# Undoing paired half-bank products in the state space branch, with the copies and taps around them rescheduled

**Trace summary.** How to read it: one execution, slowest core, us unless ns; L and a number is a source line. 1 busy time by engine, 2 the same in 40 slices (tenths; PEclk the granted TensorE clock), 3 DMA queues, 4 the chain that set the end, 5 groups by cost and what they waited for, 6 DMA issues and landing times.

```text
span 672.4 us, 9687 instructions
## 1 busy us (share of the span) xinstructions
PE 625.1 (93%) x3573; PEld 440.4 (65%) x3573; DVE 538.3 (80%) x996; ACT 310.3 (46%) x542; POOL 68.4 (10%) x81
## 2 busy tenths in 40 slices
PE   3789899999999999998999899999999898989997
PEld 1368675535455788877887687464655686768885
DVE  2769979998767978989966828999786999986663
ACT  1665372334355345454446636323654453345531
POOL 2100140025000000000001800102400000010000
PEclk9989989999999899999999999999999899999999
DMA  8993626886680746555554336586343255555531
GB/s 275 347 300 103 228 81 188 276 276 233 190 257 19 242 146 177 176 158 183 156 154 129 125 109 238 186 291 177 97 126 93 71 183 160 183 156 162 183 104 62
DMA packets 67306, 117.66 MB, mean 175 GB/s; under 512 B 11052, under 2 KB 15484, under 8 KB 67260
## 3 DMA queue, kind: packets, MB, share of 16 engines
q1 hardware_dynamic: 65316, 115.89, 54.9%
q10 hardware_dynamic: 1944, 1.16, 0.7%
HBM read 112.51 MB, written 1.38 MB: 169 GB/s over the span
## 4 chain that ended last, share of the span: by engine, by line
PE 67%; DVE 20%; ACT 3%; issue 3%; SPq 3%; DMA 2%; POOL 1%; ACTq 0%; POOLq 0%; DVEq 0%
PE proj L815 23%; PE proj L843 9%; PE proj L845 9%; PE proj L844 9%; DVE raw_split L1512 5%; DVE cvacc L1615 4%; PE side L830 4%; PE side L973 2%; PE long L785 2%; PE side L1016 2%; PE side L987 1%; DVE qkt L1512 1%; PE proj L785 1%; SPq L722 1%; PE side L1070 1%
## 5 line engine op out<-in xcount | busy, mean ns | idle before, releaser
L815 PE MATMUL proj<-raw,hT 128*128 128x512 f32 (+1 forms) x320 | 131.7, 558 | 0.0
L1615 DVE SCALAR_TENSOR_TENSOR cvacc<-cvpad,taps,cvacc 128x256 f32<-128x256 f32 x240 | 100.5, 485 | 0.1
L815 PEld LDWEIGHTS proj<-raw,hT 128*128 128x128 f32 x320 | 58.3, 190 | 58.9 <-issue 57.1
L1214 ACT ACTIVATE wide_split<-raw 128x1024 fp32r<-128x1024 f32 x56 | 58.7, 1059 | 62.3 <-PE proj L845 62.3
L844 PE MATMUL proj<-raw_split,H_split 128*128 128x512 f32 x192 | 75.9, 395 | 0.0
L1512 DVE TENSOR_TENSOR raw_split<-raw,wide_split 128x1024 fp32r<-128x1024 f32 x56 | 67.6, 1220 | 10.1 <-ACT wide_split L1214 9.4
L843 PE MATMUL proj<-wide_split,H_split 128*128 128x512 f32 x144 | 58.8, 408 | 7.6 <-DVE raw_split L1512 7.4
L845 PE MATMUL proj<-wide_split,H_split 128*128 128x512 f32 x144 | 57.4, 398 | 0.0
L1214 ACT ACTIVATE utok_split<-raw 128x1024 fp32r<-128x1024 f32 x28 | 29.6, 1057 | 34.8 <-PE proj L845 34.8
L1512 DVE TENSOR_TENSOR raw_split<-raw,utok_split 128x1024 fp32r<-128x1024 f32 x28 | 34.2, 1221 | 10.7 <-ACT utok_split L1214 10.6
L844 PEld LDWEIGHTS proj<-raw_split,H_split 128*128 128x128 f32 x192 | 36.9, 192 | 7.4
(11 more groups left out here) (263 smaller groups left out, 1304.7 us busy)
## 6 DMA issues: line engine op xcount, KB each, us to landing
raw<-in_w_in SPq DMA_DIRECT2D x104, 512.0 KB, 4.3
raw<-in_w_ada SPq DMA_DIRECT2D x48, 512.0 KB, 5.0
raw<-in_w_out SPq DMA_DIRECT2D x16, 512.0 KB, 3.8
raw<-in_w_ssm_glu SPq DMA_DIRECT2D x8, 512.0 KB, 4.0
raw<-in_w_ssm_out SPq DMA_DIRECT2D x8, 512.0 KB, 4.4
raw<-in_w_attn_out SPq DMA_DIRECT2D x8, 512.0 KB, 3.8
raw<-in_w_conv_out SPq DMA_DIRECT2D x8, 512.0 KB, 3.8
raw<-in_w_in SPq DMA_DIRECT2D x8, 256.0 KB, 3.8
```

The costliest lines, as they stand in the source:

```text
L815: m = T.matmul(proj.bank((l, u, s))[:, 0:n], lhs[:, s, kt, :], w[:, i, :], start=(kt == 0), stop=last)
L1214: S.activation(piece_room[m], piece_raw(m), ACT.Copy).then_inc(piece_hi, 1)
L1615: m = V.scalar_tensor_tensor(acc, src, taps[:, t, j:j + 1], acc, ALU.mult, ALU.add)
```

**Old kernel.**

| | us |
|---|---|
| median of 3 runs | 673.66 (673.35 to 674.24) |
| profiled execution, its own time | 674.24 |
| its span in the profile | 672.4 |
| TensorE matmuls busy | 625.1 (93%) |
| VectorE busy | 538.3 (80%) |
| ScalarE busy | 310.3 (46%) |
| GpSimd busy | 68.4 (10%) |
| granted TensorE clock, mean | 0.989 |

**Computes.**

```python
def _layer(x, mods, lp, angles, ctx_k, ctx_v, init_re, init_im):
    h = _rmsnorm(x, lp['norm_g']) * (1.0 + scale) + shift
    z = h @ lp['w_in']
    conv_in, conv_gate, ssm_in, ssm_gate, q, k, v, attn_gate, merge = jnp.split(z, cuts, axis=-1)
    ya = _conformer_conv(conv_in, ...)
    br_a = (ya * jax.nn.silu(conv_gate)) @ lp['w_conv_out']
    yb, fin_re, fin_im = _s5_bidirectional(ssm_in, ...)
    ...
    br_b = (yb * jax.nn.silu(ssm_gate)) @ lp['w_ssm_out']
    ...
    o = _blocked_attention(q, k_all, v_all)
    br_c = (o * jax.nn.silu(attn_gate)) @ lp['w_attn_out']
    g_a, g_b, g_c = jnp.split(jax.nn.sigmoid(merge), N_BRANCH, axis=-1)
    mixed = g_a * br_a + g_b * br_b + g_c * br_c
    x = x + gate * (mixed @ lp['w_out'])

def _s5_bidirectional(u, ...):      # per direction: 32 groups of 16 channels, 64 complex states
    bu = jnp.einsum('blgc,gpc->blgp', uc, b_bar)
    _, hs = lax.associative_scan(_ssm_combine, (a, bu), axis=1, reverse=rev)
    y = y + jnp.einsum('blgp,gcp->blgc', hs, c_mat).real
```

**Patch.**

- `K`: one bank takes four groups, all on partitions 0 to 47, and there are eight banks' worth instead of four.
- `Y`: one bank takes eight consecutive groups, all on partitions 0 to 63.
- The states go through two buffers, not four: the copies of quarters 0 and 1 stand in `HY`, those of 2 and 3 in `Y`, each after the product that read its buffer.
- The stages around `K` are in another order, the sums of squares of q and k are taken together, and the second half of `K` comes after the unit `sg`.
- The 20 Toeplitz DMAs are issued by SyncE behind the weight loads of the unit `ag`, not by ScalarE.
- The taps: 26 and 14 in the zone before `Y` (16 and 4 before), 19 in `Y` (8 before), 12 and 18 in each of two later portions (18 and 24 before).

```diff
-TAPS_IN_ZONE = (16, 4)
-TAPS_IN_Y = 8
+TAPS_IN_ZONE = (26, 14)
+TAPS_IN_Y = (8, 5, 6)
...
-CONV_B = (18, 24)
+CONV_B = (12, 18)
...
-            + [("UT",), ("S",), ("cp",), ("bz", 0), ("convT", 0), ("convT", 1), ("unit", "q"), ("sumsq", "q"), ("K", 0), ("unit", "kv"), ("bz", 1),
-               ("adaE", l, 2), ("sumsq", "kv"), ("K", 1), ("unit", "sg"), ("scan", 0, NCHUNK),
-               ("HY",), ("unit", "ag")] + nxt("adaE", n, 0)
+            + [("UT",), ("S",), ("cp",), ("bz", 0), ("convT", 0), ("convT", 1), ("unit", "q"), ("unit", "kv"), ("adaE", l, 2),
+               ("K", 0), ("sumsq", 0), ("sumsq", 1), ("unit", "sg"), ("bz", 1), ("K", 1), ("scan", 0, NCHUNK), ("HY",),
+               ("unit", "ag")] + nxt("adaE", n, 0)
...
@@ SyncE
-                    side.filled(sp, ("Y", l - 1, 3))
+                    sp.wait_ge(bbar_done, l)
...
+                if stg == ("unit", "ag"):
+                    toeplitz(sp, l)
@@ TensorE
-                    for i in range(2 * half, 2 * half + 2):
+                    for i in range(4 * half, 4 * half + 4):
                         key = ("K", l, i)
                         side.claim(pe, key)
                         for b in range(4):
+                            g = 4 * i + b
                             for r in range(2):
-                                for a in range(2):
-                                    g = 8 * i + 4 * a + b
-                                    m = T.matmul(side.bank(key)[64 * a:64 * a + 48, 80 * b:80 * b + 80], bz[:, r, g % 16, :],
-                                                 CP[:, r, :, g, :], start=(r == 0), stop=(r == 1))
+                                m = T.matmul(side.bank(key)[0:48, 80 * b:80 * b + 80], bz[:, r, g % 16, :],
+                                             CP[:, r, :, g, :], start=(r == 0), stop=(r == 1))
...
-                        for i in range(4):
-                            gs = [4 * q + i, G // 2 + 4 * q + i]
-                            out = [side.bank(key)[64 * a:64 * a + 64, 64 * i:64 * i + 64] for a in range(2)]
-                            for a in range(2):
-                                T.matmul(out[a], Uz[:, gs[a], :], M[:, :, gs[a] // 2, :], start=True, stop=False)
+                        for gi in range(8):
+                            g = 8 * q + gi
+                            o = side.bank(key)[0:64, 64 * gi:64 * gi + 64]
+                            T.matmul(o, Uz[:, g, :], M[:, :, g // 2, :], start=True, stop=False)
                             for r in range(2):
-                                for a in range(2):
-                                    m = T.matmul(out[a], states[q][:, 4 * a + i, r, :, :].rearrange("p s k -> p (s k)"),
-                                                 CP[:, r, 1:L + 1, gs[a], :], start=False, stop=(r == 1))
+                                m = T.matmul(o, HY[:, q % 2, gi, r, :, :].rearrange("p s k -> p (s k)"),
+                                             CP[:, r, 1:L + 1, g, :], start=False, stop=(r == 1))
@@ ScalarE
-                    if stg[1] == 1:
-                        toeplitz(act, l)
...
-                    for q in range(4):
+                    for q in range(2):
                         states_fwd(q)
                 elif k == "Y":
-                    for q in range(4):
...
+                    for q in range(4 + 1):
+                        if 2 <= q < 4:
+                            side.filled(act, ("Y", l, q - 2))
+                            states_fwd(q)
+                        if q >= 1:
+                            key = ("Y", l, q - 1)
+                            side.filled(act, key)
+                            dst = U64.rearrange("p j (g c) -> p g j c", g=G)[:, 8 * (q - 1):8 * q, :, :]
+                            S.activation(dst, side.bank(key)[0:64, :].rearrange("p (g j c) -> p g j c", g=8, j=L),
+                                         ACT.Copy).then_inc(side.freed(key), 1)
@@ VectorE
-                    dve.wait_ge(cp_done, 2 * (l + 1))
-                    for q in range(4):
+                    for q in range(2):
                         states_bwd(q)
...
                 elif k == "Y":
-                    for _ in range(TAPS_IN_Y):
-                        conv_tap(*taps_left.pop(0))
+                    for q in range(2, 5):
+                        for _ in range(TAPS_IN_Y[q - 2]):
+                            conv_tap(*taps_left.pop(0))
+                        if q < 4:
+                            side.filled(dve, ("Y", l, q - 2))
+                            states_bwd(q)
```

More of the change, by code:

```diff
@@ L192, in side_uses @@
     if k == "K":
-        return [(("K", l, 2 * stage[1] + i), 1) for i in range(2)]
+        return [(("K", l, 4 * stage[1] + i), 1) for i in range(4)]
     if k == "att":
@@ L321, in build @@
         Ug = HY[0:NS * NCHUNK].rearrange("p a g r s k -> p (a g r s k)")
-        states = [HY[:, 0], HY[:, 1]] + [t[:, :].rearrange("p (g r s k) -> p g r s k", g=8, r=2, s=NS) for t in (tA, tB)]
         geT = HYf[:, 0, :].rearrange("p (s t q) -> p s t q", s=NS, t=WT)
@@ L618, in toeplitz @@
         def toeplitz(eng, l):
-            for i in range(1, 4):
+            for i in range(5, 8):
                 side.drained(eng, ("K", l, i))
@@ L1190, in states_fwd @@
             def states_fwd(q):
-                S.activation(states[q][0:64].rearrange("p (b g) r s k -> p b (g r s) k", b=2),
-                             H[0:64, 0:NCHUNK, :].rearrange("p k (b x) -> p b x k", b=2)[:, :, 16 * q:16 * q + 16, :],
+                S.activation(HY[0:64, q % 2].rearrange("p g r s k -> p (g r s) k"),
+                             H[0:64, 0:NCHUNK, 32 * q:32 * q + 32].rearrange("p k x -> p x k"),
                              ACT.Copy).then_inc(hy_fwd, 1)
@@ L1336, in _ @@
                 elif k == "sumsq":
[L1337 to L1344, removed]
+                    s = stg[1]
+                    proj.drained(act, (l, "q", s))
+                    proj.drained(act, (l, "kv", s))
+                    for i in range(HEADS + KV):
+                        h = i // 2 + 4 * (i % 2) if i < HEADS else i
+                        m = S.activation(sq_out[:, s, HD * i:HD * i + HD], qk[:, s, HD * i:HD * i + HD], ACT.Square,
+                                         accum_out=qst[:, s, 0, h:h + 1])
+                    m.then_inc(qk_sq, 1)
                 elif k == "comb":
@@ L1400, in _ @@
                 elif k == "K":
-                    for i in range(2 * stg[1], 2 * stg[1] + 2):
+                    for i in range(4 * stg[1], 4 * stg[1] + 4):
                         key = ("K", l, i)
                         side.filled(act, key)
[L1404 to L1410, removed]
+                        src = side.bank(key)[0:48, 0:320].rearrange("p (g a i c) -> p a i g c", g=2, a=2, i=L + 1)
+                        for a in range(2):
+                            dst = KTs[:, :, a, 32 * i:32 * i + 32].rearrange("p i (g c) -> p i g c", g=2)
+                            m = S.activation(dst, src[:, a, :, :, :], ACT.Copy)
                         m.then_inc(side.freed(key), 1)
-                    if stg[1] == 1:
-                        toeplitz(act, l)
                 elif k == "att":
@@ L1643, in states_bwd @@
             def states_bwd(q):
-                V.tensor_copy(states[q][64:128].rearrange("p (b g) r s k -> p b (g r s) k", b=2),
-                              H[64:128, 0:NCHUNK, :][:, ::-1, :].rearrange("p k (b x) -> p b x k", b=2)[:, :, 16 * q:16 * q + 16, :]
+                V.tensor_copy(HY[64:128, q % 2].rearrange("p g r s k -> p (g r s) k"),
+                              H[64:128, 0:NCHUNK, 32 * q:32 * q + 32][:, ::-1, :].rearrange("p k x -> p x k")
                               ).then_inc(hy_bwd, 1)
@@ L2066, in _ @@
                     if l:
-                        side.filled(pool, ("K", l - 1, 3))
+                        side.filled(pool, ("K", l - 1, 7))
                     for i in range(2):
@@ L2087, in _ @@
                     if half:
-                        side.filled(pool, ("K", l, 1))
+                        side.filled(pool, ("K", l, 3))
                     else:
```

**Predicted.** TensorE was taken to set the time where the change acts. The terms 8.6 + 10 + 5 - 4 gave about +20 us: 693.5 us, range 686 to 700, slower at 0.95.

**After the run.** Run time went up by 2.9%.

The changed kernel takes 692.31 us (median of 4 runs, 690.74 to 694.21) against 673.5 us for the kernel before (4 runs, 670.71 to 674.24): ratio 1.0288, 95% interval 1.0248 to 1.033. It is 18.8 us slower. The profiled execution of the changed kernel took 691.89 us, with a span of 690.1 us.

A forecast was written before the change was run, and what follows sets the result against it.

The forecast's parts named there:

- TensorE sets the time there, so the longer products are paid in full: Input projections and state space products: one gapless TensorE queue, so longer products cost fully unless VectorE holds the stage's end.
- Kernel products, +8.6 us: Each half of the kernel products would take 4.5 us instead of 2.35, four times, +8.6 us.
- Output stage, +10 us: 192 records of the output stage at about 55 ns each: 10.6 us for 5.6, twice, +10 us.
- Waiting for the Toeplitz copies, +5 us: 20 copies on SyncE behind the gate's weight loads need 13 us, landing just after its matmuls: +2.5 us per layer, +5.
- Copies of states two and three, 0 to +1 us: State copies, 1.3 us on VectorE, fit inside the next 2.7 us product, so 0 to +1 us.
- Given back by the earlier taps, 4 us: 21 conv taps per layer run earlier and TensorE's 13.8 us of split-weight waits shrink: 4 us given back.
- The strongest way to the other side: Pairs never overlapped, copies land in time, earlier taps remove over half the waits: near 668 us; faster 0.03, same 0.02.

**Why the prediction was right, and which terms were off.**

The main cause of the 18.8 us: in the state space branch, neighbouring small f32 matmuls had written the lower and the upper 64 partitions of a PSUM bank in turns, and ran at the same time. All of them on the lower partitions, they run one after the other. A half of the kernel products went from 2.35 to 4.56 us (four of them, +8.8 us), the output stage from 5.77 to 11.46 us at full clock (two of them, +11.4 us). The kernel before, with nothing but the order of these matmuls altered so that each half of a bank was filled in one run, took 685.9 us instead of 673.3, with +7.34 us in each of the two stretches that hold them; at the changes from one half to the other that were left, records of both halves started together. The changed kernel with the pairs back in the kernel products alone took 684.4 us instead of 692.3.

- **TensorE sets the time there, so the longer products are paid in full: right.** The stretches with them grew by 13.53 and 11.71 us.
- **Kernel products, +8.6 us: right**, 8.8 measured. The estimate took the passes of 80 moving columns from the slope of longer matmuls, 67 to 75 ns; over the whole half it was 71.3.
- **Output stage, +10 us: a little low**, 11.4 measured. Records of 64 moving columns took 60 ns and not 55. The prediction also set 10.6 us against 5.6, where the trace before gives 5.77 us (30 ns a record, not 29); with that the term would have been +9.6 us.
- **Waiting for the Toeplitz copies, +5 us: high for the wait, right for the cost.** The wait was 2.23 and 1.60 us, 3.8 in all. The prediction left out that TensorE's granted clock went from 1.00 to about 0.5 (1.2 GHz instead of 2.4) a microsecond after the longer wait, for 3.3 us of the output stage, which costs 1.6 us more. With the copies issued from two queues the waits and the slow stretch were gone and the kernel took 687.1 us.
- **Copies of states two and three, 0 to +1 us: right**, TensorE waited for none of them in the changed kernel.
- **Given back by the earlier taps, 4 us: low by 1 to 2 us.** With the old shares of taps the changed kernel took 698.2 us, 5.9 more. The waits for split weights, by which the term was sized, fell by 4.2 us in the whole run (13.8 to 9.6). The term left out the wait for the finished convolution, 1.4 us before and none after. TensorE's waits in the part from the second layer's scores to the end, in the kernel before:

```profile
PE proj L843 <- DVE raw_split L1512: 5.8, 5, 2.3
PE side L830 <- DVE cvacc L1615: 1.4, 1, 1.4
```

The first is 2.7 us in the changed kernel. All of TensorE's time without work in this part is 13.8 us in the kernel before and 9.1 in the changed one, 4.7 less. The rest of the 7.3 us that this part lost is busy time, 175.5 to 172.9 us, with a granted clock of 0.98 in the first two quarters before and 1.00 after. No run shows that to come from the taps: two other kernels with the new shares of taps were busy there for 175.8 and 174.4 us. In the first layer nothing was given back, and the wait for split weights stayed at 3.9 us.

The costs came to 25.6 us where the terms said 23.6, the gain to 5 or 6 us where they said 4. The two errors nearly cancel, and the forecast came out 1.2 us from the measured 692.3. So a sum that is right does not show each of its terms to be.

The strongest way to the other side was that the pairs never overlapped and so would cost the same alone. The profile before already spoke against it: 64 records of 80 moving columns in 2.35 us are 37 ns apiece, about half of what the columns of one record need. That need is read from eight records of 512 columns in the same chain, 0.84 ns a column, which makes 67 ns for 80 columns and 54 ns for 64:

```profile
97.25 3.44 PE proj L815 x8
```

The records of one half alone, 71 and 60 ns, are only 4 to 6 ns above this. So what the change lost is the concurrency, and not that it put records adding to the same place directly behind each other: a stall of that kind has no room. The duration of one record in the profile says nothing on this. It is 233 ns in both kernels; only the distance from one start to the next tells. These are the rows of line 987 in the kernel before and in the changed one (shortest, median and longest ns; first and last start):

```profile
L987 PE MATMUL side<-EC,bz x256: 232/233/270, 113.8 to 446.8; 128*48 128x80 f32 x128
```

```profile
L987 PE MATMUL side<-EC,bz x256: 232/233/270, 123.5 to 478.4; 128*48 128x80 f32 x128
```

The Trainium skill, page "TensorEngine Tiling (Array Packing)", section "Theoretical Speedup", gives up to twice the speed when one of the small dimensions is at most 64. By that rule, the trace agrees: 4.56 to 2.35 us is 1.94, and 11.46 to 5.77 us is 1.99, for weights of 48 and 64 columns.

Why the taps paid only in the second layer: taps moved into a stretch where TensorE is the limit cost nothing, and they gain where VectorE is the limit. The part from the scores to the end of the second layer was in good part VectorE's before. The chain's shares of that part, before and after:

```profile
by line: DVE cvacc L1615 15.1%; PE proj L815 14.7%; DVE raw_split L1512 11.2%; PE proj L843 10.1%; PE proj L845 9.7%; PE proj L844 9.7%; issue 4.1%; PE side L830 3.2%; PE side L1016 2.5%; DVE qkt L1512 2.2%; PE side L1105 1.9%; PE long L103
```

```profile
by line: PE proj L844 19.6%; PE proj L846 19.0%; PE proj L845 19.0%; PE proj L816 15.3%; PE side L831 3.9%; PE side L1016 2.7%; issue 2.2%; PE side L1103 2.0%; DVE qkt L1506 1.9%; PE long L1033 1.7%; DVE raw_split L1506 1.7%; DVE gates L150
```

The taps (`cvacc`) made 15.1% of the chain there and the low parts of the weights (`raw_split`) 11.2%; after, the taps are gone from it and the low parts are at 1.7%. In the first layer, in the part from the scores to the second layer's projections, the low parts had only 2.6% of the chain before and after, and that part stayed at 244.7 us: there was nothing to win.

**What to carry to other kernels.**

Where a stage has many matmuls with at most 64 weight columns and TensorE sets its time, let neighbours write the two halves of the partitions in turns, and read the success from the span of the group, not from the duration of one record. The order of issue carries most of it: the same places in the bank, filled one half after the other, lose three quarters of the gain. When such a stage gets longer or shorter, count again how much VectorE work fits beside it, and whether small DMAs issued one by one from one queue still land in time.

**What the runs showed of the hardware that was not expected.**

- **A wait of 2.2 us was followed by the lower clock, one of 1.6 us was not.** In the changed kernel TensorE was busy at a granted clock of 1.00 up to the wait of 2.23 us, went on at 1.00 for about 1 us, and then had 0.5 for about 3.3 us. After waits of 2.58 us (changed kernel with the old shares of taps) and 2.86 us (with the pairs back in the kernel products) in the same place, the records slowed down in the same way, from 0.35 us for six to 0.64. After 1.60 us in the second layer the clock stayed at 1.00, and with no wait at 1.00 too. The length of one wait does not settle it, though. Ahead of the first split weights of the second layer's last part TensorE had three short waits in less than 4 us: 0.22, 0.79 and 0.69 us in the kernel before, where the clock then was at 0.50 for about 3 us, and 0.21, 0.79 and 0.69 us in the changed one, where it stayed at 1.00. The Trainium skill, page "TensorE: Matmul & The Clock Gate", section "What's actually happening", says that the clock is at 1.2 GHz when the engine idles and that activity brings it to 2.4. The trace agrees on the two levels; in the waits themselves the granted clock still read 1.00.
- **A change of halves hides more than one record.** With each half of a bank filled in one run, 64 records of the kernel products took 3.86 us where a single half throughout took 4.56: 0.70 us for three changes, about three records' worth (71 ns each) at each. The output stage shows the like, 10.1 against 11.5 us. At its changes the first record of the new half starts together with one of the old half that has three more behind it (167.97 us both; the next of the old half start at 168.03 and 168.09). TensorE thus starts it ahead of three records that the program puts before it. Why it is three and not one was not tried.
- **One kernel's times spread by 5 us** (670.3 to 675.0 for the kernel before) with no change in its work. The profiled executions show where some of it comes from: the first part varied from 96.96 to 98.92 us, and dips of the clock fall in different places, such as 0.94 over 46 us in the last part with the copies issued from two queues, where the changed kernel had 1.00.
